# Hybrid encoder layer: the preparation of the scan's operands inside the input projection, column tiles in another order

**Trace summary.** How to read it: one execution, slowest core, us unless ns; L and a number is a source line. 1 busy time by engine, 2 the same in 40 slices (tenths; PEclk the granted TensorE clock), 3 DMA queues, 4 the chain that set the end, 5 groups by cost and what they waited for, 6 DMA issues and landing times. The chain is left out here.

```text
span 3593.2 us, 64195 instructions
## 1 busy us (share of the span) xinstructions
PE 3080.1 (86%) x23034; PEld 2157.4 (60%) x23035; DVE 1912.9 (53%) x2720; ACT 1302.2 (36%) x1846; POOL 459.2 (13%) x634
## 2 busy tenths in 40 slices
PE   6999343899999958868669999899999999999968
PEld 4888121688888845656535555454545666666646
DVE  4111587344444426767544555464646666566655
ACT  3111231343434316754323333243334444444421
POOL 3100223121111110000310100010000000000021
PEclk9999665999999967988779999999999999999989
DMA  5322233333333341015276767667677899998973
GB/s 171 109 93 70 73 136 136 113 100 98 109 113 96 92 154 36 24 47 164 59 259 214 265 216 265 216 219 258 231 248 252 317 337 341 338 339 317 338 296 143
DMA packets 392828, 665.11 MB, mean 185 GB/s; under 512 B 44621, under 2 KB 140569, under 8 KB 391705
## 3 DMA queue, kind: packets, MB, share of 16 engines
q1 hardware_dynamic: 340488, 532.32, 42.4%
q0 software_dynamic: 29456, 66.38, 5.6%
q10 hardware_dynamic: 22816, 65.54, 5.2%
HBM read 546.92 MB, written 117.20 MB: 185 GB/s over the span
## 5 line engine op out<-in xcount | busy, mean ns | idle before, releaser
L2015 DVE TENSOR_TENSOR wrest<-wslot,whigh 128x2048 fp32r<-128x2048 f32 x264 | 586.8, 2284 | 10.7 <-ACT whigh L1932 10.0
L1932 ACT CAST whigh<-wslot 128x2048 fp32r<-128x2048 f32 x264 | 483.7, 1900 | 1.4 <-issue 1.4
L2226 PE MATMUL hc<-wslot,aTt 128*128 128x512 f32 x1024 | 455.9, 598 | 0.0
L2226 PEld LDWEIGHTS hc<-wslot,aTt 128*128 128x128 f32 x1024 | 186.8, 190 | 233.1 <-issue 212.6
L2174 PE MATMUL hc<-whigh,xparts 128*128 128x512 f32 x544 | 223.7, 411 | 0.0
L2175 PE MATMUL hc<-wrest,xparts 128*128 128x512 f32 x544 | 216.9, 399 | 0.0
L2176 PE MATMUL hc<-whigh,xparts 128*128 128x512 f32 x544 | 216.4, 398 | 0.0
L663 ACT COPY N<-pb 128x256 f32<-128x256 f32 x288 | 107.3, 373 | 274.3 <-PE pb L793 254.6
L1936 ACT ACTIVATE sig<-glu 128x512 f32<-128x512 f32 (+1 forms) x80 | 50.6, 632 | 408.6 <-DVE glu L2027 340.2
L2182 PE MATMUL hc<-whigh,xparts 128*128 128x512 f32 x480 | 196.4, 409 | 0.0
L2183 PE MATMUL hc<-whigh,xparts 128*128 128x512 f32 x480 | 190.2, 396 | 0.0
(11 more groups left out here) (406 smaller groups left out, 6087.1 us busy)
## 6 DMA issues: line engine op xcount, KB each, us to landing
wslot<-in_w SPq DMA_DIRECT2D x192, 2048.0 KB
expert_out<-zeros ACTq DMA_DIRECT2D x15, 2048.0 KB, 7.6
scan_ops<-res SPq DMA_DIRECT2D x8, 2048.0 KB, 8.0
opt<-scan_ops SPq DMA_DIRECT2D x64, 256.0 KB, 3.1
expert_out<-yo ACTq DMA_DIRECT2D x64, 256.0 KB, 7.3
win<-in_w_in SPq DMA_DIRECT2D x27, 512.0 KB, 4.0
zT<-z POOLq DMA_DIRECT2D x27, 512.0 KB, 3.0
byhead<-scan_ops SPq DMA_DIRECT2D x128, 64.0 KB, 2.9
```

The source lines that it names most:

```text
L1932: nc.scalar.copy(part_of(w_high[c], h), part_of(w[c], h)).then_inc(high_made, 1)
L2015: nc.vector.tensor_tensor(part_of(w_rest[c], h), part_of(w[c], h), part_of(w_high[c], h), ALU.subtract).then_inc(rest_made, 1)
L2226: return nc.tensor.matmul(hc[c][:], aT[:, q, :], w[c][:, q, :], start=False, stop=(q == ND - 1))
```

**Old kernel.**

- median of 3 runs: 3587.63 us (3585.69 to 3594.27)
- the profiled execution: 3594.7 us, its span 3593.2 us
- PE busy: 3080.1 us (86%)
- DVE busy: 1912.9 us (53%)
- ACT busy: 1302.2 us (36%)
- POOL busy: 459.2 us (13%)
- DMA: 665.11 MB, mean 185 GB/s
- mean granted TensorE clock: 0.917 of full speed

**Task.**

```python
u = rmsnorm(h, norm_mix_g)
z = u @ w_in                       # 1024 x 3456: 1920 columns for RWKV, 1536 for attention
z_rw = z_rw + (centred_shift(z_rw) - z_rw) * mu       # 0.5 * (previous + next token)
r, k, v, wd, ad, gd = split(z_rw)  # 512, 512, 512, 2*64, 2*64, 128 columns
w_log = -softplus(-(w0 + tanh(wd) @ w2)) - 0.5        # for each of two directions
decay = exp(-exp(w_log))
a = sigmoid(a0 + ad @ a2)
g = sigmoid(gd) @ g2
kk = k * k_k ; kk = kk * rsqrt(sum_per_head(kk * kk) + 1e-12)
k_dir = k * (1 + (a - 1) * k_a)
b_dir = kk * a
# a bidirectional scan over time takes r, decay, k_dir, v, -kk, b_dir
bonus = sum_per_head(r * mean_over_directions(k_dir) * r_k) * v
```

**Modification.**

- `project_in` and `rwkv_prepare` become one stage, `project_and_prepare`, with 27 steps written out instead of loops. Column tiles are taken in the order: 3 low-rank tiles, then for each channel tile its r, k and v tile and two attention tiles (the last channel tile is followed by the remaining six).
- A channel tile's preparation is cut into five parts, dealt over the five steps from the v tile's successor on (steps 6 to 25 in all). Each engine runs its share of a part between its projection duties of that step.
- RWKV columns stay in SBUF; only the attention columns go to `zT`, from one buffer that ScalarE fills whole. VectorE no longer copies projection results.
- The rest part of a weight tile overwrites the weight tile, so a tile is loaded after the projection that used its buffer. Exponentials and rates are written into the result buffer and multiplied there in place. Several scratch buffers exist once instead of once for each direction, and `ksum` lives in the place of the gate tile.
- All stores and loads of the stage are issued by SP in one order. The split of the expert biases moves to GpSimd in `differential_attention`, and a zeroed tile is made in `rwkv_scan` instead of `start_up`.

```diff
...
+        F = 2 * D_FF + D
+        b_rest = sb("brest", [EXPERTS, F])
+        b_part = sb("bpart", [EXPERTS, F], BF16)
+        b_loaded, b_split, b_stored = sem("b_loaded"), sem("b_split"), sem("b_stored")
+        B = Steps("part0 rest1 part1 rest2 part2")
...
+            pool.wait_ge(b_loaded, 32)
+            for i in range(PARTS):
+                if i:
+                    line(f"rest{i}", pool.tensor_tensor(b_rest[:], b_rest[:], b_part[:], ALU.subtract))
+                    pool.wait_ge(b_stored, i * 16)
+                line(f"part{i}", pool.tensor_copy(b_part[:], b_rest[:]))
+                pool.dma_start(biases[:, i, :], b_part[:]).then_inc(b_stored, 16)
...
+def project_and_prepare(nc, k, u_high, u_rest, w_in, zT, mu, w0, w2, a0, a2, k_k, k_a, r_k, ops, vals, bonus, gate_in,
+                        end_decay):
...
+    att = lambda i, n: [3 * RW_TILES + 3 + i + j for j in range(n)]
+    of_channel = lambda c: [c + i * RW_TILES for i in range(3)]
+    cols = [3 * RW_TILES + i for i in range(3)]
+    for c in range(RW_TILES):
+        cols += of_channel(c) + (att(2 * c, 2) if c < RW_TILES - 1 else att(2 * c, 3 * DA_HEADS - 2 * c))
+    assert sorted(cols) == list(range(IN_TILES))
+    STEPS = len(cols)
+    R_, K_, V_ = range(3)
+    with ExitStack() as ctx:
...
+            at = (nc.sbuf_base + 31) // 32 * 32
+            w.append(sb(f"win{s}", [P, ND, P]))
+            w_rest.append(nc.alloc_sbuf_tensor_at(f"winr{s}", [P, ND, P], F32R, offset=at))
+        w_high = [sb(f"winh{s}", [P, ND, P], F32R) for s in range(R)]
+        za = sb("za", [P, T])
+        zr = [sb(f"zr{i}", [P, T + 2]) for i in range(3)]
+        low = [sb(f"low{i}", [P, T + 2]) for i in range(3)]
...
+        lw_w = [sb(f"lora{i}", [P, P]) for i in range(4)]
+        kk, wide = (sb(n, [P, T]) for n in ("kk", "wide"))
...
+        soft, acc = sb("soft", [P, T]), sb("accl", [P, T])
+        res = [sb(f"res{d}", [P, 4, T]) for d in dirs]
+        RES_A, RES_R, RES_B, RES_K = range(4)
+        dec = [sb(f"dec{d}", [P, NCH]) for d in dirs]
+        tot = sb("tot", [P, NCH])
+        bon, exc = (nc.alloc_sbuf_tensor_at(n, [P, T], F32, offset=k.x_at + i * T * 4) for i, n in enumerate(("bon", "exc")))
+        ksum = low[2][:, 1:T + 1]
+        zp = [ctx.enter_context(nc.psum_tensor(f"zp{s}", [P, T], F32)) for s in range(2)]
...
+        A = Steps(" ".join(["high.0", "high.1"] + sum([
+            {2: ["tanh"], 4: ["sig"]}.get(q, [])
+            + in_part(q, "sw0 | sa0 root ex0 in0 en0 dc0 | sw1 | sa1 ex1 in1 en1 dc1 |")
+            + ([f"high.{q + 2}"] if q + 2 < STEPS else []) + [f"out.{q}"] for q in slots], [])))
+        V = Steps(" ".join(["one_minus", "half", "omka", "split.0", "split.1"] + sum([
+            ([f"sum{q - 1}", f"mul{q - 1}", f"low{q - 1}"] if 1 <= q <= 3 else [])
+            + in_part(q, "mk rk kkr sq mr rr scan0 exc0 | m0 kd0 kkinv wide | scan1 tot1 exc1 inc1 mv rv |"
+                         "m1 kd1 kk r0 a0 k0 q1 | r1 a1 k1 b0 b1 bv")
+            + ([f"split.{q + 2}"] if q + 2 < STEPS else []) for q in slots], [])))
...
+            def load_w(q):
+                if q >= R:
+                    sp.wait_ge(pes, M(f"z.{q - R}"))
+                sp.dma_start(w[q % R][:], w_view[:, :, cols[q] * P:(cols[q] + 1) * P]).then_inc(w_loaded[q % R], 16)
...
+            def store(c):
+                here = slice(c * P, (c + 1) * P)
+                sp.dma_start(vals[here, :], rkv[V_][:]).then_inc(kept, 16)
+                for d in dirs:
+                    sp.wait_ge(dves, V(f"b{d}.{c}"))
+                    sp.dma_start(ops[d][here], res[d][:]).then_inc(stored[d], 16)
+                    sp.wait_ge(cut, c * 2 + 2)
+                    sp.dma_start(end_decay[d][here], dec[d][:]).then_inc(stored[d], 16)
+                sp.wait_ge(dves, V(f"bv.{c}"))
+                sp.dma_start(bonus[here, :], bon[:]).then_inc(kept, 16)
...
+            for q in slots:
+                c, f = part(q)
+                if q + R < STEPS:
+                    load_w(q + R)
+                if kind(q)[0] == "att":
+                    sp.wait_ge(acts, A(f"out.{q}"))
+                    sp.dma_start(zT[cols[q] * P:(cols[q] + 1) * P, :], za[:]).then_inc(z_stored, 16)
...
+                if f == 2 and c + 1 < RW_TILES:
+                    load_lora(c + 1)
+                if f == 4:
+                    store(c)
...
+            pool.wait_ge(dves, V("low2"))
+            for c in range(RW_TILES):
+                if c:
+                    pool.wait_ge(dves, V(f"bv.{c - 1}"))
+                    pool.wait_ge(kept, c * 32)
+                for x, i in (("k", K_), ("r", R_), ("v", V_)):
+                    pool.wait_ge(acts, A(f"out.{cols.index(c + i * RW_TILES)}"))
+                    line(f"s{x}.{c}", tt(rkv[i][:], zr[i][:, 0:T], zr[i][:, 2:T + 2], ALU.add))
+                if not c:
+                    pool.wait_ge(gate_stored, 16)
+                pool.wait_ge(dves, V(f"kd1.{c}"))
+                line(f"kb.{c}", tt(ksum, res[0][:, RES_K, :], res[1][:, RES_K, :], ALU.add))
+                line(f"q0.{c}", tt(ksum, ksum, rkv[R_][:], ALU.mult))
+                pool.wait_ge(dves, V(f"kk.{c}"))
+                for d in dirs:
+                    line(f"bb{d}.{c}", tt(rate[d][:], kk[:], rate[d][:], ALU.mult))
+                for d in dirs:
+                    pool.wait_ge(acts, A(f"dc{d}.{c}"))
+                    last = (NCH - 1) * (1 - d)
+                    pool.memset(dec[d][:, last:last + 1], 0.0).then_inc(cut, 1)
...
+            def split(q):
+                s = q % R
+                dve.wait_ge(acts, A(f"high.{q}"))
+                line(f"split.{q}", nc.vector.tensor_tensor(flat(w_rest[s]), flat(w[s]), flat(w_high[s]), ALU.subtract))
...
+                def undecayed(d):
+                    dve.wait_ge(acts, A(f"sa{d}.{c}"))
+                    if c:
+                        dve.wait_ge(stored[d], c * 32)
+                    line(f"m{d}.{c}", nc.vector.tensor_scalar(res[d][:, RES_K, :], rate[d][:], col(5), col(7), ALU.mult,
+                                                              ALU.add))
+                    line(f"kd{d}.{c}", mul(res[d][:, RES_K, :], res[d][:, RES_K, :], ky[:]))
+                def with_r_a(d):
+                    dve.wait_ge(acts, A(f"dc{d}.{c}"))
+                    line(f"r{d}.{c}", mul(res[d][:, RES_R, :], r[:], res[d][:, RES_R, :]))
+                    line(f"a{d}.{c}", nc.vector.scalar_tensor_tensor(out=res[d][:, RES_A, :], in0=res[d][:, RES_A, :],
+                                                                     scalar=-1.0, in1=kk[:], op0=ALU.mult, op1=ALU.mult))
+                def with_k(d):
+                    dve.wait_ge(pools, G(f"kb.{c}"))
+                    line(f"k{d}.{c}", mul(res[d][:, RES_K, :], res[d][:, RES_K, :], res[d][:, RES_B, :]))
+                if f == 0:
...
+                    line(f"kkr.{c}", nc.vector.tensor_scalar(kk[:], ky[:], col(4), None, ALU.mult))
+                    line(f"sq.{c}", mul(wide[:], kk[:], kk[:]))
...
+                    undecayed(0)
+                    dve.wait_ge(acts, A(f"root.{c}"))
+                    line(f"kkinv.{c}", nc.vector.reciprocal(norm[:], norm[:]))
+                    line(f"wide.{c}", nc.vector.tensor_copy(wide[:].rearrange("p (n e) -> p n e", e=HEAD),
+                                                            norm[:].unsqueeze(2).to_broadcast([P, 2 * NT, HEAD])))
+                elif f == 2:
+                    dve.wait_ge(acts, A(f"sw1.{c}"))
+                    line(f"scan1.{c}", nc.vector.tensor_tensor_scan(acc[:], k.scan_keep[:], soft[:], 0.0, ALU.mult,
...
+                    shifted("v", V_)
+                elif f == 3:
+                    undecayed(1)
+                    dve.wait_ge(pes, M(f"kk.{c}"))
+                    line(f"kk.{c}", mul(kk[:], kk[:], psY[:]))
+                    with_r_a(0)
+                    with_k(0)
+                    dve.wait_ge(pools, G(f"q0.{c}"))
+                    line(f"q1.{c}", nc.vector.tensor_scalar(ksum, ksum, col(6), 0.5, ALU.mult, ALU.mult))
+                else:
+                    with_r_a(1)
+                    with_k(1)
+                    for d in dirs:
+                        dve.wait_ge(pools, G(f"bb{d}.{c}"))
+                        line(f"b{d}.{c}", mul(res[d][:, RES_B, :], rate[d][:], res[d][:, RES_B, :]))
+                    dve.wait_ge(pes, M(f"bonus.{c}"))
+                    if c:
+                        dve.wait_ge(kept, c * 32)
+                    line(f"bv.{c}", mul(bon[:], psY[:], v[:]))
+            dve.wait_ge(par_loaded, 16 * 8)
+            line("one_minus", nc.vector.tensor_scalar(mixc[:, 1, :], mixc[:, 0, :], -1.0, 1.0, ALU.mult, ALU.add))
+            line("half", nc.vector.tensor_scalar(mixc[:, 2, :], mixc[:, 0, :], 0.5, None, ALU.mult))
+            line("omka", nc.vector.tensor_scalar(parv[:, 7, :], parv[:, 5, :], -1.0, 1.0, ALU.mult, ALU.add))
+            split(0)
...
+            for q in slots:
```

(92 more changed lines are left out.)

425 lines of the change are left out of this document (177 added, 248 removed).

**Forecast.** Two stages run in sequence, projection bound by TensorE and preparation by VectorE; the change puts the second under the first. Saving 246 - 40 - 6 = 200 us gave a forecast of 3390 us, between 3362 and 3425.

**Effect.** Change in run time: -3.2%.

| | before | after |
|---|---|---|
| median | 3586.66 us (3585.06 to 3594.27, 4 runs) | 3473.44 us (3470.23 to 3477.96, 4 runs) |
| ratio | 1 | 0.9675, 95% interval 0.9664 to 0.9687 |
| span of the profiled execution | 3593.2 us | 3476.5 us |
| mean granted TensorE clock | 0.917 | 0.933 |
| DMA | 665.11 MB | 649.57 MB |

What follows compares the result with a forecast made beforehand.

Steps and rivals of the forecast that it cites:

- what is removed: From the projection's last copy at 368 us to the last bonus product at 614 us: 246 us off the path.
- what comes back: In the merged stage: 40 us beyond the projections alone over four channel tiles, and 6 us at the end.
- VectorE's period: VectorE's time for one channel tile in the merged stage, its work and the seam: about 64 to 66 us.
- VectorE's work beyond the five projections: Per channel tile, VectorE needs 52 us and five splits of 1.33 us, 59 us, against TensorE's 55 us.
- TensorE's own matmuls of the preparation: Ten matmuls of 0.69 us and sixteen small ones, 7 to 10 us a channel tile, fitting inside VectorE's period.
- seams between channel tiles: Between channel tiles VectorE waits for the bonus store and the next neighbour sum, some 5 us by estimate.
- last projection tile and its store after the preparation: At the merged stage's end, the last projection tile, its copy and store finish some 6 us after the preparation.
- VectorE's excess: Four VectorE periods of 64 to 66 us in the merged stage cost 40 us more than the projections alone.

**Why the prediction had the right direction and was wrong in size.**

**Main cause of the outcome.** The kernel went from 3586.7 to 3473.4 us because VectorE's preparation of the scan's operands now runs while TensorE does the projection. With every other part of the change kept and only the overlap taken away, the kernel took 3602.3 us in one run (the kernel before took 3591.0 us beside it), and its scan stage began at 645.2 us, where it had begun at 643.0 us before the change; with the overlap it begins at 522.5 us. The spared round trip through DRAM and the results in place show no gain of their own in that run, though the alternation of engines, with TensorE at a granted clock of 0.81, and a later start may hide one of some 20 us by estimate.

**Right: what is removed.** The forecast took 246 us off the path, from the projection's last copy to the last bonus product. The traces give 246 us and 4 us more, 250.1 us in all, since the way from the end of the stage to the scan's first mask product is 24.9 us instead of 28.8.

**Wrong: what comes back.** The forecast gave back 46 us, on the reasoning that VectorE's period of 64 to 66 us for a channel tile sets the pace. The merged stage's last tile is done 129.6 us later than the old projection's:

| term | forecast, us | measured, us |
|---|---|---|
| VectorE's work beyond the five projections, four tiles | some 20 (59 to 61 against 55) | 0 |
| TensorE's own matmuls of the preparation, 4 x 12.25 | 0, hidden under VectorE's work | 49.0 |
| seams between channel tiles | some 20 (5 a tile) | 48.8, in three |
| TensorE's wait for the scaled `ksum`, the input of the bonus matmuls | 0 | 24.1 |
| start of the stage | 0 | 8.0 |
| last projection tile and its store after the preparation | 6 | in the way to the scan |

The measured terms add up to 129.9 us. Until the scan begins 250.1 - 129.6 = 120.5 us are saved, and in the rest of the span the one trace takes 3.8 us more than the other.

**The step that failed: the seam at "some 5 us".** The forecast gave a seam some 5 us, for the store of the bonus and the next neighbour sum. After the bonus product of one channel tile VectorE stood still for 24.4 us. GpSimd's neighbour sums of k, r and v for the next tile all stood behind one wait for the store of v and that of the bonus, though only the sum of v overwrites a buffer that is being stored. The bonus store was issued last by the sync engine, which stood for 7.0 us at a weight load for a projection that had not ended, and it landed 11.8 us after its issue, behind 4 MB of results. Each seam step (the time from one finished projection tile to the next) was 30.3 to 31.0 us long instead of 14.4. With the wait left on the sum of v alone, VectorE's idle fell to 1.9 us and the kernel took 3432.0 us. With the wait kept and the bonus stored ahead of the results it took 3438.7 us in one run: most of the seam was the place in the queue. The forecast had the dependence in view and priced it as a short store and a sum; the order in which one queue issues and the sizes ahead in it were in the diff, and were not followed.

**Missed: an order inside VectorE's part.** In its fourth part VectorE makes `ksum` ready after three products that run beside GpSimd. The same multiply takes 3.3 us here and 1.2 us in the next part, when GpSimd has ended. Timelines in the changed kernel: VectorE from the start of the fourth part, with the multiply and `ksum`, and the multiply of the other direction; then GpSimd.

```profile
190.03 0.81 DVE L2483 TENSOR_SCALAR res<-rate,parv 128x1024 f32<-128x1024 f32 x1 [2.94 <-ACT rate L2602]
...
199.13 3.30 DVE L2450 TENSOR_TENSOR res<-res 128x1024 f32<-128x1024 f32 x1
202.46 2.72 DVE L2528 TENSOR_SCALAR low<-low,parv 128x1024 f32<-128x1024 f32 x1
...
209.00 1.23 DVE L2450 TENSOR_TENSOR res<-res 128x1024 f32<-128x1024 f32 x1
...
198.09 6.53 POOL L2424 TENSOR_TENSOR rate<-kk,rate 128x1024 f32<-128x1024 f32 x2
204.69 0.54 POOL L2445 MEMSET dec<- 128x1 f32 x2
```

The forecast added up VectorE's part over a whole channel tile (59 us for five steps) and so could not see that one step of it is longer than the 10.9 us that the projection gives: the fourth part starts at 190.0 us, when ScalarE's rate is there, and `ksum` is scaled at 205.2 us, 15.2 us later, while the projection beside it ends at 201.5. TensorE waited 3.8 us in each of four tiles and lost 24.1 us in all. With `ksum` scaled one operation sooner, ahead of the multiply, the kernel took 3456.2 us, and the wait fell to 0.6 us at most. The Trainium skill, page "GPSIMD Engine Reference", section "Specifications", says that GpSimd's SBUF interfaces are shared with VectorE, with contention when VectorE has two SBUF inputs; the trace agrees, 3.30 against 1.23 us. No run here took GpSimd's work away to isolate it.

**Missed: the start.** The eight small parameter loads stand ahead of VectorE's first weight split, which ran at 78.6 us instead of 70.2 (VectorE in the changed kernel, its first instruction after the wait for the parameters). The first finished tile came 8.0 us later, at 93.0 us and not 85.0.

```profile
77.97 0.17 DVE L2541 TENSOR_SCALAR mixc<-mixc 128x15 f32<-128x15 f32 x1 [13.48 <-DMA parv<-in_rw_r_k]
```

**Wrong: which engine sets the pace.** The forecast let TensorE's additions hide under VectorE's period, at 7 to 10 us a channel tile. They are 12.25 us and on the path. The estimate counted ten matmuls in the code at 0.69 us each; in the trace each f32 matmul of this kind stands as two instructions, 64 for the 32 that the code issues for `psX` (groups by line of the changed kernel, 0 to 530 us; busy us, then mean ns of one), so ten are twenty:

```profile
L2641 PE MATMUL psX<-low,lora 128*128 128x512 f32 x64 | 30.1, 591 | 0.0
```

Two of the code's matmuls lengthen a step by 1.73 us (12.61 against 10.88), 0.87 us each, and eight small ones by 1.8 us (14.41 against 12.61). The projection's matmuls, with operands in fp32r, stand as one each (432 of each kind, 27 x 16). With the three waits shortened or gone the period is 67.5 us and TensorE is busy 346 of 349 us: it is TensorE's stage, not VectorE's. In size this error nearly cancelled, by luck: 49 us of matmuls stood where 40 us of VectorE's excess, its seams among them, had been forecast.

**Closure.** With the sums of k and r no longer waiting for the stores, `ksum` scaled sooner and the first two weight splits ahead of the wait for the parameters, the kernel took 3400.4 us, and the scan began 79.1 us sooner than in the changed kernel, of 48.8 + 24.1 + 8.0 = 80.9 us in the table. Of the 79.1 us, 69.3 lie after the first finished tile (48.8 and 20.6 are what its seam and `ksum` steps gave back), and 9.9 ahead of it, where the start-up before it also happened to end 2.2 us sooner in this trace. That is 10 us from the forecast of 3390 us, which is no proof of its sum: the forecast had some 20 us for seams, which this kernel no longer has, and no time on the path for TensorE's 49 us of matmuls. The 3.8 us of the later stages are not clear of the spread between traces: from the start of the scan to the end of the span the kernel before took 2950.2 us, the changed kernel 2954.1, and the five variants of it, alike in those stages, 2950.5 to 2956.2.

**What to carry to other kernels.**

When a stage is laid under another, price it step by step and engine by engine, not by totals: a part that is longer than its step holds the other engine even where the sum fits. Follow every wait on a store through the one queue that issues it, with what stands ahead in program order and in bytes; here the place of 512 KB behind 4 MB, and a wait for a projection that the store does not need, made 24 us of a seam priced at 5. Put the wait on the one instruction that shares the buffer, and use an experiment that keeps all of a change but its overlap to see what the rest of it is worth.

**What the runs showed of the hardware.**

An idle of TensorE cost more than its length here. The first seam step was longer than its undisturbed kind by 15.9 us, and TensorE idled 12.1 us in it; the rest is the granted clock, which was 0.50 of full speed, the 1.2 GHz level, when TensorE started again (246.5 to 251.0 us). Matmuls of the projection then took 0.63 us, and 0.39 us later on (TensorE's timeline in the changed kernel):

```profile
251.44 0.63 PE L2635 MATMUL zp<-u_high,winr 128*128 128x512 f32 x1
...
300.34 0.39 PE L2635 MATMUL zp<-u_high,winr 128*128 128x512 f32 x1
```

The same holds for the short waits: 15.3 us of idle in four made the steps 24.1 us longer, and after the first of them the granted clock was 0.65 (206 to 212 us). The Trainium skill, page "TensorE: Matmul & The Clock Gate", section "Part 1: The HAM clock gate", names 1.2 GHz for an idle and 2.4 GHz for a busy array; the trace agrees, with 0.50 after the idle and 1.00 in the undisturbed steps.
